# A decoder step with mixture-of-experts layers: norm and routing merged into the phase ahead, and each expert's first products issued ahead of the preceding expert's last ones

## What was changed

Three things.

**Merged norm and routing.** A class `NormRoute` puts norm and routing into `out_proj_phase` (layer 0) and `glu_phase` (layer 1). In layer 0 each tile is squared, scaled and turned when its add is done. The scaling writes a tile's columns sorted by their remainder by eight and so reads `h` and the gain at a step of eight elements; gather and turns then read contiguous columns. The logits are computed turned, with the router's weights as the stationary operand (padded to 64 columns, two halves side by side), copied out and folded back. The choice has fewer steps, and the products for the whole counts come behind the signal for the earlier ones. A place is now just 32 times the expert plus the rank; a token beyond 32 gets a far number. The list of extra slots (`list_more`) is made by VectorE behind expert 7. SP issues the router's small loads ahead of the ring's first units, and ring units wait for the products that used their slots and no longer for a phase's end. Semaphores are cleared inside the next phase, by GpSimd. `glu_phase` has two accumulators in place of four.

**Order in the experts.** TensorE takes gate and up of expert b, then turns and down of b - 1. Combination, gather and turning back move one expert later. The one-hots are signalled before the weighted ones are made (`picked`, then `mixed`); VectorE writes the hidden rows sorted for the turns.

**The exit.** The loop over extra slots stands behind a test of `total` against zero.

The diff, cut:

```diff
+    def clear_within(self, pool):
+
+        for n in self.dirty:
+            pool.sem_clear(range(n, n + 1))
+        self.dirty = []
...
+                nr.load(sp)
                 behind(sp)
+                sp.wait_ge(done, 3)
+                last_units(sp)
+
+            @block.gpsimd
+            def _(pool):
+                nr.tables(pool)
+                k.clear_within(pool)
...
+                for t in range(2):
+                    nr.square(act, t)
+                    nr.root(act, t + 1, t, t + 1)
+                nr.leave_a(act, 0)
+                nr.square(act, 2)
+                nr.root(act, 3, 2, 3)
+                nr.leave_a(act, 1)
+                nr.logits_out(act, 1, 0, 256)
+                nr.leave_a(act, 2)
+                nr.logits_out(act, 2, 256, NTOK)
+                nr.gates(act)
...
+                    nc.vector.tensor_tensor(k.h[:, t, :], acc[:, 2 * t:2 * t + 2].rearrange("p a b -> p (a b)"), k.h[:, t, :], ALU.add
+                                            ).then_inc(nr.h_ready, 1)
+                    nr.invert(dve, t, t + 1)
+                    nr.scale(dve, t + 1, t)
                 dve.wait_ge(done, 3)
                 for half in range(2):
                     h = k.h[0:NS, 2, half * 512:(half + 1) * 512]
-                    nc.vector.tensor_tensor(h, acc[64 * half:64 * half + 64, 2, 0, :], h, ALU.add)
+                    nr.own.inc(nc.vector.tensor_tensor(h, acc[64 * half:64 * half + 64, 4, :], h, ALU.add))
+                nr.own.sync()
+                dve.sem_inc(nr.h_ready, 1)
+                nr.leave_v(dve, 0)
+                nr.invert(dve, 2, 3)
+                nr.scale(dve, 3, 2)
+                nr.leave_v(dve, 1)
+                nr.leave_v(dve, 2)
+                nr.choose(dve)
 
 
...
+    def load(self, sp):
+
+        li, k = self.li, self.k
+        sp.dma_start(self.gain[:], k.i["norm2"][li].partition_broadcast(P)).then_inc(self.gained, 16)
+        sp.wait_ge(self.blank, 2)
+        for dst, src in ((self.w[:, :, 0:GROUPS], k.i["moe_w_group"][li].rearrange("(p c) n -> p c n", c=KC)),
+                         (self.w[:, :, PAD:NL], k.i["moe_w_expert"][li].rearrange("(p c) n -> p c n", c=KC)),
+                         (self.bias[:, 0:GROUPS], k.i["moe_b_group"][li].partition_broadcast(P)),
+                         (self.bias[:, PAD:], k.i["moe_b_expert"][li].partition_broadcast(P)),
+                         (self.before[:], k.c["before"]), (self.fold[:], k.c["fold"])):
+            sp.dma_start(dst, src).then_inc(self.loaded, 16)
...
+    def scale(self, dve, n, t):
+
+        r = ROWS[t]
+
+        def columns(a):
+            return a.rearrange("p (n c) -> p c n", c=KC)
+
+        dve.wait_ge(self.rooted, n)
+        if t == 0:
+            dve.wait_ge(self.gained, 16)
+        self.k.nc.vector.scalar_tensor_tensor(out=self.xn[0:r, t, :].rearrange("p (c n) -> p c n", c=KC),
+                                              in0=columns(self.k.h[0:r, t, :]), scalar=self.rstd[0:r, t:t + 1],
+                                              in1=columns(self.gain[0:r, :]), op0=ALU.mult, op1=ALU.mult).then_inc(self.normed, 1)
...
+        def products(tiles, lo, hi):
+            pe.wait_ge(self.left_a, tiles)
+            pe.wait_ge(self.left_v, tiles)
+            for c in range(4):
+                for half in range(2):
+                    last = T.matmul(small[64 * half:64 * half + 64, lo:hi], self.w[:, 4 * half + c, :],
+                                    self.xT[:, 4 * half + c, lo:hi], start=c == 0, stop=c == 3)
+            last.then_inc(self.logits_t, 1)
...
+        turn(0)
+        turn(1)
+        pe.wait_ge(self.loaded, 96)
+        products(2, 0, 256)
+        turn(2)
+        folds(1, (0, 1))
+        products(3, 256, NTOK)
+        folds(2, (2,)).then_inc(self.logits, 1)
...
+        last.then_inc(self.counted, 1)
+        for s in range(TILES):
+            last = T.matmul(self.turn[:, 0, 0:NE], self.ones[0:ROWS[s], :], self.both[0:ROWS[s], s, :], start=s == 0, stop=s == TILES - 1)
+        last.then_inc(self.counted, 1)
...
+        own.sync()
+        V.tensor_tensor(self.both[:], oh[:, :, 0, :], oh[:, :, 1, :], ALU.add).then_inc(self.chosen, 1)
+
+        own.do(V.tensor_reduce(self.gs[:], self.ge[:], X, ALU.add))
+        own.do(V.reciprocal(self.wg[:], self.gs[:]))
...
+        dve.wait_ge(self.counted, 1)
+        dve.wait_ge(self.normed, TILES)
+        for t in range(TILES):
+            r = ROWS[t]
+            own.inc(V.tensor_tensor(self.sel[0:r, t], oh[0:r, t],
+                                    self.small[0:r, NE * t:NE * (t + 1)].unsqueeze(1).broadcast_to([r, 2, NE]), ALU.mult))
+        own.sync()
+        own.do(V.tensor_reduce(rank[:], self.sel[:], X, ALU.add))
+        own.inc(V.tensor_scalar(self.over[:], rank[:], SLOT - 0.5, FAR, ALU.is_ge, ALU.mult))
+        own.do(V.scalar_tensor_tensor(out=route["near"][:], in0=ef[:], scalar=float(SLOT), in1=rank[:], op0=ALU.mult, op1=ALU.add))
+        own.inc(V.tensor_tensor(route["near"][:], route["near"][:], self.over[:], ALU.add))
+        dve.wait_ge(self.counted, 2)
+        own.inc(V.tensor_copy(route["cnt"][:], self.turn[:, 0, 0:NE]))
...
-                    last = nc.tensor.matmul(hps[64 * q:64 * q + 64, j * SLOT:(j + 1) * SLOT], hid[strip, j:WIDE:4],
+                    last = nc.tensor.matmul(hps[64 * q:64 * q + 64, j * SLOT:(j + 1) * SLOT], hid[strip, 64 * j:64 * j + 64],
...
-                    last = nc.tensor.matmul(xps[:].rearrange("p a b -> p (a b)")[:, c * n:(c + 1) * n], xn[0:r, t, c:D:KC],
+                    last = nc.tensor.matmul(xps[:].rearrange("p a b -> p (a b)")[:, c * n:(c + 1) * n], xn[0:r, t, c * P:(c + 1) * P],
...
+            eng.wait_ge(listed, 1)
             total = eng.value_load(route["total"][:], min_val=0, max_val=MORE)
-            with eng.Fori(0, MORE_ROUNDS) as i:
-                with eng.If(MORE_ROUND * i < total):
-                    for j in range(MORE_ROUND):
-                        with eng.If(MORE_ROUND * i + j < total):
-                            body(MORE_ROUND * i + j)
+            with eng.If(0 < total):
...
+                def down(b):
+                    q, i = divmod(b, QUAD)
+                    pe.wait_ge(hidden, b + 1)
...
+                    hidden_turns().then_inc(h_turned, 1)
+                    pe.wait_ge(h_copied, b + 1)
+                    if b:
+                        pe.wait_ge(ycopied_v, b)
+                        pe.wait_ge(ycopied_a, b)
+                    ring.wait(pe, UNITS * b + 2)
+                    down_products(ring.slot(UNITS * b + 2)).then_inc(y_done, 1)
...
                 gather(0)
                 for b in range(NE):
...
-                    if i == 2:
+                    if i == QUAD - 1:
                         turn_back(q)
                     ring.wait(pe, UNITS * b)
...
-                    if i == 0 and q:
+                    if b:
+                        down(b - 1)
+                    if i == 1 and q:
                         combine(q - 1)
-                    if i == 1 and q + 1 < QUADS:
+                    if i == 2 and q + 1 < QUADS:
                         gather(q + 1)
-                    pe.wait_ge(hidden, b + 1)
...
+                down(NE - 1)
                 combine(QUADS - 1)
...
-                    if i == 1 and q + 1 < QUADS:
+                    if b:
...
                         own.inc(V.tensor_tensor(pick[b][:, t, 0:n], one[0][:, t, 0:n], one[1][:, t, 0:n], ALU.add))
+                    own.sync()
+                    dve.sem_inc(picked, 1)
+                    for t in range(TILES):
...
                     own.sync()
+                    dve.sem_inc(mixed, 1)
...
+                def list_more():
+
+                    rank, ef, limits = route["rank"], route["ef"], route["limits"]
+                    own.inc(V.memset(ones[:], 1.0))
+                    own.do(V.tensor_tensor(cmp[:], route["cnt"][:].unsqueeze(2).broadcast_to([P, NE, MOST - 1]),
+                                           limits[:, 1:].unsqueeze(1).broadcast_to([P, NE, MOST - 1]), ALU.is_gt))
+                    own.do(V.tensor_reduce(nblk[:], cmp[:], X, ALU.add))
+                    own.do(V.tensor_tensor_scan(incl[:], ones[:], nblk[:], 0.0, ALU.mult, ALU.add))
+                    own.inc(V.tensor_tensor(first[:], incl[:], nblk[:], ALU.subtract))
+                    own.inc(V.tensor_copy(route["total"][:], incl[0:1, NE - 1:NE]))
...
+                    dve.sem_inc(listed, 1)
+
+                one_hots(route["near"], P, 0)
+                x_copy(0)
...
+                for b in range(NE):
+                    q, i = divmod(b, QUAD)
+                    if b:
+                        hidden_copy(b - 1)
+                    dve.wait_ge(silu, b + 1)
+                    V.tensor_tensor(by_turn(hid[HI, :]), columns(gu[b % 2][HI, 0:WIDE]), columns(act_g[HI, :]), ALU.mult).then_inc(hidden, 1)
+                    if b:
+                        y_copy(b - 1)
```

(39 more changed lines are left out.)

502 lines of the change are left out of this document (262 added, 240 removed).

## The computation

```
def _rms(x, g):
    y = x * lax.rsqrt(jnp.mean(x * x, axis=-1, keepdims=True) + EPS)
    return y * g
...
def _hier_moe(x, w_group, b_group, w_expert, b_expert, w13, w2):     # 4 groups of 8 experts
    pg = jax.nn.softmax(xf @ w_group + b_group, axis=-1)
    g = jnp.argmax(pg, axis=-1)                                      # one group for a token
    wg = jnp.take_along_axis(pg, g[:, None], axis=1)[:, 0]
    le = (xf @ w_expert + b_expert).reshape(n_tok, MOE_GROUPS, MOE_PER_GROUP)
    le_g = jnp.take_along_axis(le, g[:, None, None], axis=1)[:, 0]
    tv, ti = lax.top_k(le_g, MOE_TOPK)                               # two experts of that group
    we = jax.nn.softmax(tv, axis=-1) * wg[:, None]
...
    hb = xf[toks] @ w13[e]                                           # 1024 -> 2 x 512
    y = (jax.nn.silu(hb[:, :D_EXPERT]) * hb[:, D_EXPERT:]) @ w2[e]   # 512 -> 1024
...
for li in range(DEPTH):
    h = h + mixer(_rms(h, norm1[li]))
    h = h + _hier_moe(_rms(h, norm2[li]), ...)
return _rms(h, norm_f), ...
```

## Where the time went without the edit

| | us |
|---|---|
| median of three runs | 1687.6 (1684.27 to 1690.76) |
| the profiled execution | 1686.48 |
| its span | 1684.6 |
| mean granted clock of TensorE | 0.799 |

### One profiled run, no edit

One profiled execution on the slowest core, in us unless ns is written; L12 is line 12 of the kernel. 1 busy time (PEld: TensorE's weight loads), 2 busy tenths in 40 slices (PEclk: granted clock), 3 DMA queues, 4 the chain that ended last, 5 costly groups with the idle time before them and its releaser, 6 DMA issues. The chain is left out here.

```text
span 1684.6 us, 26396 instructions
## 1 busy us (share of the span) xinstructions
PE 1376.3 (82%) x11415; PEld 853.2 (51%) x11415; DVE 559.9 (33%) x1374; ACT 233.1 (14%) x481; POOL 76.9 (5%) x88
## 2 busy tenths in 40 slices
PE   7999887957999999899745457995699989998873
PEld 4556663344655555556325346544465546554531
DVE  1025554042122212221228998124312231222112
ACT  1011112010000100011114133202010010001101
POOL 0100101000000000000002900000000000000000
PEclk9999878965778877877865578896677887788886
DMA  7422554742799999999932002635289999999992
GB/s 232 150 75 75 165 161 154 314 168 119 325 427 426 427 428 426 427 427 426 427 116 57 0 1 101 234 148 218 83 355 428 427 426 427 428 427 427 426 426 112
DMA packets 70142, 465.18 MB, mean 276 GB/s; under 512 B 14940, under 2 KB 32604, under 8 KB 44764
## 3 DMA queue, kind: packets, MB, share of 16 engines
q1 hardware_dynamic: 67572, 461.53, 67.2%
q10 hardware_dynamic: 2448, 1.87, 0.4%
HBM read 456.66 MB, written 6.72 MB: 275 GB/s over the span
## 5 line engine op out<-in xcount | busy, mean ns | idle before, releaser
L1434 PE MATMUL xps<-pick_e,token_rows 128*128 128x128 f32 (+1 forms) x768 | 254.7, 483 | 30.0 <-DVEq L1646 16.9
L1434 PEld LDWEIGHTS xps<-pick_e,token_rows 128*128 128x128 f32 (+1 forms) x768 | 201.7, 327 | 85.6 <-issue 42.5
L1410 PE MATMUL gu<-ring,xgT_e 128*32 128x256 f32 x3456 | 217.5, 406 | 23.8 <-DMA ring<-in_moe_w 22.2
L1410 PEld LDWEIGHTS gu<-ring,xgT_e 128*32 128x32 f32 x3456 | 117.8, 118 | 115.8 <-issue 29.0
L1426 PE MATMUL yps<-ring,hidT_e 128*32 128x256 f32 x1376 | 121.2, 512 | 21.3 <-DVE hidT_e L1659 19.4
L454 PE MATMUL z_ps<-win_ring,xT 128*128 128x384 f32 x384 | 127.5, 488 | 0.8 <-PEq L224 0.8
L1418 PE MATMUL hps<-ident,hid_e 32*64 32x32 f32 x1024 | 73.5, 287 | 34.5 <-DVE hid_e L1653 34.5
L1418 PEld LDWEIGHTS hps<-ident,hid_e 32*64 32x64 f32 x1024 | 66.1, 209 | 67.5 <-DVE hid_e L1653 53.0
L1653 DVE TENSOR_TENSOR hid_e<-gu,act_g_e 64x256 f32<-64x256 f32 x64 | 27.3, 427 | 216.1 <-ACT act_g_e L1587 212.9
L454 PEld LDWEIGHTS z_ps<-win_ring,xT 128*128 128x128 f32 x384 | 71.6, 190 | 49.3 <-issue 2.7
L1624 DVE COPY xgT_e<-xps 128x512 f32<-128x512 f32 x16 | 11.1, 692 | 247.3 <-PE xps L1434 247.3
(11 more groups left out here) (370 smaller groups left out, 1517.7 us busy)
## 6 DMA issues: line engine op xcount, KB each, us to landing
ring<-in_moe_w SPq DMA_DIRECT2D x151, 2048.0 KB, 26.4
wg_first<-in_moe_w SPq DMA_DIRECT2D x21, 2048.0 KB, 26.5
wg_rest<-in_moe_w SPq DMA_DIRECT2D x20, 2048.0 KB, 27.4
win_ring<-in_w_in_even SPq DMA_DIRECT2D x12, 1536.0 KB, 10.6
ring<-in_w_out_even SPq DMA_DIRECT2D x4, 1536.0 KB, 11.3
wg_first<-in_s_w_glu SPq DMA_DIRECT2D x2, 2048.0 KB, 10.4
wg_rest<-in_s_w_glu SPq DMA_DIRECT2D x2, 2048.0 KB, 14.7
kv<-in_cache_k SPq DMA_DIRECT2D x8, 256.0 KB, 3.6
```

Of the source, the lines that this page charges most:

```text
L1410: last = nc.tensor.matmul(out[STRIP[q], 0:WIDE], x[:, c, :], units[half][:, at:at + WIDE], start=c == 0, stop=c == KC - 1)
L1434: last = nc.tensor.matmul(xps[:].rearrange("p a b -> p (a b)")[:, c * n:(c + 1) * n], xn[0:r, t, c:D:KC], rows_of[0:r, t, 0:n], start=t == ...
```

## On the chip

The edit saved 3.3% of the run time.

The changed kernel takes 1633.45 us in the median (1629.82 to 1634.4, four runs), the kernel before 1688.01 in the same comparison: ratio 0.9674, 95% interval 0.965 to 0.9698. The profiled execution took 1629.82 us with a span of 1627.7, 56.9 less than before.

The account below looks back on a forecast made before the run. Weight DMA was taken to bound the expert stage, so only its start and end count. Terms 2 x (12.5 + 1.5) + 7 + 3.6 - 5 + 6.7 = 40.3 us off 1687.6 gave 1647.3 us, range 1628 to 1663.

Parts of the forecast that it names:

- the holes: DMA silences behind the first experts, 8.0 us in layer 0 and 4.6 in layer 1, forecast to fall to 1 each.
- What bounds: Expert stage: weight DMA sets the pace at 4.98 us per 2 MB unit; only its start and end can gain.
- the second silence: DMA idle 8.0 us (435.4 to 443.4) in layer 0's experts, four more units in, the next slot waiting; layer 1 4.6.
- Norm and routing: From residual add to first one-hots: logits 3.5, choice 0.7, counting 1.6, placement 5.2, one-hots 1.5; 12.5 us saved a layer.
- The gather's layout: First gather of each layer: contiguous in place of stepped reads save 1.5 us, bounds 0 and 7.2.
- The new order's start: First experts: earlier freed slots cut DMA's silence from 8.0 and 4.6 us to 1 each, saving 7 and 3.6.
- The rival 'the order gives nothing': Start of the experts: holes come to today's silence, 10.6 us of the sum gone, 1658 us; chance 0.15.
- Behind the last unit: End of the expert stage: two experts' down products behind the last gate and up lose 2.5 us a layer (1.5 to 4).
- The exit: Between experts and next phase: one test jumps over empty branch rounds, with the clearing block 6.7 us saved (3 to 10).
- Nothing for the rest: Inside the stage: later slot release, extra list, split one-hots, small loads and two GLU accumulators change nothing.
- The rival of a clock that stays up: TensorE keeps 2.4 GHz from merged norm through first gather: 3 plus 5 us more a layer, 1631 us; chance 0.17.
- TensorE as the bound at 1.2 GHz: Rival in the expert stage: 68.0 us a quad passes DMA's 59.8, 131 us added, 1778 us; chance 0.04.

Follow-up runs that it names:

- run 1: The changed kernel with the old order in the experts put back, merged routing, contiguous gather, late list and exit test kept: 1631.15 us, ratio 0.9677.
- run 7: The changed kernel with 26 extra TensorE products a layer, results unused, in its waits during the routing: 1629.09 us, ratio 0.9671.
- run 8: The changed kernel with the list of extra slots made ahead of the first one-hots: 1645.41 us, ratio 0.9776.
- Run 9: The changed kernel with extra TensorE products during the routing cut to the length of the waits, some ahead of layer 1's first turns: 1611.73 us, ratio 0.9562.
- run 4: The changed kernel with normed columns in natural order, so gather and turns step over eight columns, new order kept: 1634.92 us, ratio 0.9692.
- run 5: The changed kernel with the old order in the experts and natural columns, leaving merged routing, late list and exit test: 1648.94 us, ratio 0.9784.
- run 3: The kernel before with only the test of the count against zero around the loop over extra slots: 1681.04 us, ratio 0.9955.
- run 2: The kernel before with only the new order in the experts, gathers still stepping over eight columns: 1675.37 us, ratio 0.9934.
- run 6: The kernel before with only contiguous columns: scaling writes them sorted, the gather reads them so: 1669.73 us, ratio 0.9923.

## Looking back

### Why the prediction came out as it did

The direction and the range hold (1628 to 1663, measured 1633.45), and so does the main mechanism: the time at which DMA starts for good, plus bytes, plus the work behind the last unit. What doesn't hold is the share of each edit. The sum was 14 us short in the medians: 40.3 us forecast, 54.6 measured. Of the 16.6 us missing by the table above, 4.1 lie ahead of the restarts, 6.8 in the holes and 6.9 behind the last landings; unchanged code takes 1.1 off. Point by point:

- **What bounds.** Right. The expert stage runs at 4.985 us a unit (433.7 us for 87) in the changed kernel, as the prediction's 4.98, and in runs 1, 7, 8 and 9 alike: only the starts and the ends moved. (One reading is off: ahead of the second silence five units come in, not four, as 26.5 us at 394 GB/s are 10.4 MB. The 82 units behind it are right.)
- **Norm and routing.** Counting to one-hots was 4.5 us in place of 11.6 (6.8 saved forecast, 7.1 measured), one-hots to gather 2.1 (1.5 and 1.5), choice 0.9 (0.7 forecast). Logits came 6.3 us earlier and not 3.5: a scaling takes 2.08 us, below the 2.2 of one strided operand, and the work behind the last copy took 6.5 us (350.94 to 357.44) in place of 7.2 to 8.2. The upper bound of 6 was passed by a little.
- **The gather's layout.** The step that failed. It priced the first gather alone (1.5 forecast, 1.2 measured, right), at 1.2 GHz. Inside the stage a contiguous gather takes 8.5 us at 2.4 GHz and a strided one 15.6 to 16.2, and takes the clock down with it; the second gather stands exactly where the silence was. So the holes that I gave to the order alone (10.6 us forecast, 17.4 measured) are closed by the layout as well: with merged routing by either one (runs 1 and 4). The rule of the Trainium skill (TensorE: Matmul & The Clock Gate, section LDWEIGHTS (loading the stationary operand)), by which a load goes by its columns alone, does not hold for these products: loads of 128 columns took 0.25 us with the step and 0.13 contiguous at the same clock, 20 against 35 passes in 6 us (run 4).
- **The new order's start.** The holes closed wholly, where I had left 1 us in each. And the price of the hole was too small: I counted silence (8.0 and 4.6 us) and not the thin traffic ahead of it, which stands in two windows of the kernel before:

```profile
408.90:435.40 26.50, 24.03 (x179) 16.58 (x171) 5.40 (x20) 1.48 (x4) 0.00 (x0) 0.69 0.94 394
1211.00:1239.60 28.60, 26.11 (x216) 18.81 (x208) 6.09 (x21) 2.07 (x5) 0.00 (x0) 0.74 0.89 368
```

  6% of 26.5 and 11% of 28.6 us are 1.6 and 3.1 more: 9.6 and 7.7, measured 9.2 and 8.2. In layer 1 that doubles the term.
- **The rival 'the order gives nothing'.** Its conclusion held beside the contiguous gather (run 1), its mechanism did not: no hole remains with the new order, and the contiguous gather alone had closed it already. With natural columns the order is worth some 15 us by the ratios of runs 4 and 5. The time of 1658 did not come, as it let the silence stand.
- **Behind the last unit.** 2.5 us lost forecast, 1.8 and 1.0 measured; and a term was missing: 2 us gained in each combination, since TensorE comes to it at 2.4 GHz.
- **The exit.** 6.7 us forecast, with the clearing block; 7.5 measured from last add to next phase; the test alone gave 7.0 in run 3.
- **Nothing for the rest.** Right as far as tested: the list's 6 us are hidden (run 8).
- **The clock.** The rival of a clock that stays up did not hold at the first gathers (0.50), where I had put it, and did hold in the stage (0.88 against 0.81), as the gathers no longer bring it down. Run 9 shows that it was worth 9.7 to 11.4 us a layer; the 8 a layer of my rival left out counting and first products. That this rival's 1631 lies nearer to the measured 1633 than the forecast does is chance, as the clock that it asks for wasn't granted at the gather. TensorE as the bound at 1.2 GHz did not come, though waits for weights do bring the clock down here: it fell 31 times in the two stages of the changed kernel, each time behind such a wait, and rose again.
- **Unchanged code** moved too, 1.4 us one way and 2.5 the other. The first is within what the profiles differ by (the first add starts at 332.3 to 338.1 us over all runs). The second goes with one read-back in layer 1's mixer that landed 2.2 us later, and is more than one execution's: its first reader starts 28.1 to 30.9 us into that phase in the eight profiles with merged routing, 26.9 to 27.4 in the other four. The cause stays open.

### What to carry to other kernels

Look at each stall for all the edits of a change that could end it; if two can, their gains don't add, and only a run with each alone tells. Price a stall by the bytes that are missing from the full rate up to its end, not by the silent stretch. Where TensorE waits ahead of its critical work, fitted filler products can pay for the clock, and filler that ends late takes it all back.

### What the runs showed of the hardware

The gather's products, stationary operand at a step of eight columns, go at 0.30 us a pass at 1.2 and at 2.4 GHz alike (run 4); contiguous, at 0.30 and 0.17 (changed kernel). So at the low clock the layout hides most of its price: the first gather took 16.26 us before and 15.05 after.

The clock fell in all 70 strided gathers inside the stages of five runs (the kernel before, 2, 3, 4 and 5), in run 4's second one with TensorE shown busy 6.00 us of 6.00 on both sides of the fall. Of the 98 contiguous ones in the other seven it fell in one (layer 0 of run 6), and four of run 1 stood at 1.2 GHz from start to end, 15.06 us each. The 31 falls in the two stages of the changed kernel came behind waits of 2.6 to 6.5 us; with TensorE idle for 103 of 434 us the clock was still 0.88 in the mean.

A 32-bit product of 512 columns takes 0.88 us at 2.4 GHz, as two instructions (run 7). Five rounds of branches with nothing to do cost 7.0 us over two layers (run 3).
